# Attention with keys that carry minus the softmax scale: the masked minimum is the exponential's bias

## The edit

The scale moves into the keys, with a minus sign: into the copies out of PSUM (memory, indexer and context keys) and into the ropes (the other two mixers' keys), where two tensor products become products with a scalar and a tensor. The mask constants turn positive and the row maximum becomes a row minimum. Without a sink the minimum is the bias of the exponential; with a sink one instruction combines the two. The exponential's scale is -1.

```diff
--- before.py
+++ after.py
@@ -73,7 +73,7 @@
     def put(name, a):
         c[:, CCOL[name]:CCOL[name] + a.shape[1]] = a
 
-    ge, le, gt = (np.where(ok, 0.0, NEG).astype(np.float32) for ok in (k >= q, k <= q, k > q))
+    ge, le, gt = (np.where(ok, 0.0, -NEG).astype(np.float32) for ok in (k >= q, k <= q, k > q))
     for name, a in (("ge", ge), ("ge2", ge), ("le", le), ("le2", le), ("gt", gt)):
         put(name, a)
     put("ident", np.eye(P, dtype=np.float32))
@@ -387,7 +387,7 @@
             return buf[64 * j:64 * j + 64, c, t * P:(t + 1) * P]
 
         def mem_steps(l):
-            return [dict(nh=2, nk=256, mask=None, scale=0.125, sink=None,
+            return [dict(nh=2, nk=256, mask=None, sink=None,
                          qk=[(j * S, q_tile(QM, c, j, t), MK[l][64 * j:64 * j + 64, c, :]) for j in range(2)],
                          pv=[[(MV[l][:, kb_, (2 * c + j) * 64:(2 * c + j + 1) * 64]) for kb_ in range(2)] for j in range(2)],
                          out=[(64 * j, 64, t) for j in range(2)])
@@ -396,12 +396,12 @@
         am_range = add_steps(mem_steps(0), ROWT, [whole(8), whole(9)])
         a_range = add_steps(
             [dict(nh=1, nk=(t + 1) * P, mask=cst("le", P) if t == 0 else PICK[:, t - 1, 0:(t + 1) * P],
-                  scale=128 ** -0.5, sink=None,
+                  sink=None,
                   qk=[(0, AQ[:, h, t * P:(t + 1) * P], AK[:, h, 0:(t + 1) * P])],
                   pv=[[AV[:, kb_, h * P:(h + 1) * P] for kb_ in range(t + 1)]], out=[(0, P, h % 4)])
              for t in range(ROWT) for h in range(A_HEADS)], 4, [heads_of_tile(t, h4) for t in range(ROWT) for h4 in range(2)])
         b_range = add_steps(
-            [dict(nh=2, nk=min(t + 1, 2) * P, mask=cst("le", P) if t == 0 else cst("gt", 2 * P), scale=0.125,
+            [dict(nh=2, nk=min(t + 1, 2) * P, mask=cst("le", P) if t == 0 else cst("gt", 2 * P),
                   sink=par("sink_b", 2 * c, 2),
                   qk=[(j * S, q_tile(BQ, c, j, t),
                        BK[64 * j:64 * j + 64, c // 4, max(t - 1, 0) * P:(t + 1) * P]) for j in range(2)],
@@ -430,7 +430,7 @@
                 return [*(CV[:, b, cols] for b in loc), *(CVX[:, b, cols] for b in range(2)), *(CV[:, b, cols] for b in tail)]
 
             n = len(loc) + 2 + len(tail)
-            return dict(nh=2, nk=n * P, mask=cst(mask, n * P), scale=0.125, sink=par("sink_c", 2 * c, 2),
+            return dict(nh=2, nk=n * P, mask=cst(mask, n * P), sink=par("sink_c", 2 * c, 2),
                         qk=[(2 * j * S + b * P, q_tile(CQ, c, j, t), keys(j)[b]) for b in range(n) for j in range(2)],
                         pv=[vals(j) for j in range(2)], out=[(64 * j, 64, t) for j in range(2)])
 
@@ -659,7 +659,8 @@
                     for n in range(st["nh"]):
                         sm = probs_of(s, n)
                         src = sm if st["mask"] is not None else ps[:, scores_at(s, n):scores_at(s, n) + W]
-                        last = nc.scalar.activation(sm, src, ACT.Exp, bias=ST[:, s % 2, 2 + n:3 + n], scale=st["scale"],
+                        low = n if st["sink"] is None else 2 + n
+                        last = nc.scalar.activation(sm, src, ACT.Exp, bias=ST[:, s % 2, low:low + 1], scale=-1.0,
                                                     accum_out=ST[:, s % 2, 4 + n:5 + n])
                         if st["sink"] is not None:
                             last = nc.scalar.activation(ST[:, s % 2, 6 + n:7 + n], st["sink"][:, n:n + 1], ACT.Exp,
@@ -765,7 +766,7 @@
                     if name == "memkv":
                         act.wait_ge(memkv.done, 2 * u + c + 1)
                         dst = (MV if u % 2 else MK)[u // 2]
-                        nc.scalar.activation(dst[:, c, :], bank(i % 2, 0, 256), ACT.Copy).then_inc(memkv.free, 1)
+                        nc.scalar.activation(dst[:, c, :], bank(i % 2, 0, 256), ACT.Copy, scale=1.0 if u % 2 else -0.125).then_inc(memkv.free, 1)
                 if p in AFTER_PAIR:
                     hi_split(AFTER_PAIR[p])
                 if p in (6, 7):
@@ -787,10 +788,10 @@
             def rank_copy(n):
                 if n < 8:
                     act.wait_ge(uk.done, n + 1)
-                    nc.scalar.activation(AK[:, n, :], bank(n % 2), ACT.Copy).then_inc(uk.free, 1)
+                    nc.scalar.activation(AK[:, n, :], bank(n % 2), ACT.Copy, scale=-(128 ** -0.5)).then_inc(uk.free, 1)
                     act.wait_ge(uk.free, n + 1)
 
-                    nc.scalar.activation(AK[0:32, n, :], KROPE[0:32, :], ACT.Copy).then_inc(qkv_ready, 1)
+                    nc.scalar.activation(AK[0:32, n, :], KROPE[0:32, :], ACT.Copy, scale=-(128 ** -0.5)).then_inc(qkv_ready, 1)
                     return
                 if n == 8:
                     act.wait_ge(qkv_ready, 9)
@@ -870,7 +871,7 @@
             ph = PH["ctx"]
             next_hi(ph, 0, 0)
             act.wait_ge(ph.done, 1)
-            nc.scalar.activation(CKX[:], bank(0, 0, MEM), ACT.Copy).then_inc(ph.free, 1)
+            nc.scalar.activation(CKX[:], bank(0, 0, MEM), ACT.Copy, scale=-0.125).then_inc(ph.free, 1)
             for t in range(2):
                 act.wait_ge(ph.done, t + 2)
                 nc.scalar.activation(CVX[:, t, :], bank(1 + t, 0, P), ACT.Copy).then_inc(ph.free, 1)
@@ -982,7 +983,7 @@
 
             ropes = []
 
-            def rope(src, dst, cos, sin, half, done, count, n=P, swapped=None):
+            def rope(src, dst, cos, sin, half, done, count, n=P, swapped=None, scale=1.0):
 
                 if swapped == "bank":
                     sw = bank(7)[0:n, :]
@@ -997,8 +998,12 @@
                 if half == 16:
                     mask = [(i + 16) % 32 for i in range(32)]
                 step(nc.vector.stream_shuffle(sw, src, mask))
-                step(nc.vector.tensor_tensor(sw, sw, sin[0:n, :], ALU.mult))
-                step(nc.vector.tensor_tensor(dst, src, cos[0:n, :], ALU.mult))
+                for out, given, table in ((sw, sw, sin), (dst, src, cos)):
+                    if scale == 1.0:
+                        step(nc.vector.tensor_tensor(out, given, table[0:n, :], ALU.mult))
+                    else:
+                        step(nc.vector.scalar_tensor_tensor(out=out, in0=given, scalar=scale, in1=table[0:n, :],
+                                                            op0=ALU.mult, op1=ALU.mult))
                 nc.vector.tensor_tensor(dst, dst, sw, ALU.add).then_inc(done, 1)
 
             def attend(rng, between=None):
@@ -1017,19 +1022,18 @@
                     for n in range(st["nh"]):
                         src = ps[:, scores_at(s, n):scores_at(s, n) + W]
                         if st["mask"] is None:
-                            ins = nc.vector.tensor_reduce(o[:, n:n + 1], src, AX.X, ALU.max)
+                            ins = nc.vector.tensor_reduce(o[:, n:n + 1], src, AX.X, ALU.min)
                         else:
                             ins = nc.vector.tensor_tensor_reduce(
-                                probs_of(s, n), src, st["mask"], 1.0, PICKED,
-                                ALU.add, ALU.max, o[:, n:n + 1])
-                    step(ins)
+                                probs_of(s, n), src, st["mask"], 1.0, -PICKED,
+                                ALU.add, ALU.min, o[:, n:n + 1])
                     nh = st["nh"]
                     if st["sink"] is None:
-                        nc.vector.tensor_scalar(o[:, 2:2 + nh], o[:, 0:nh], -st["scale"], None, ALU.mult).then_inc(max_ready, 1)
+                        ins.then_inc(max_ready, 1)
                     else:
-                        step(nc.vector.scalar_tensor_tensor(out=o[:, 8:8 + nh], in0=o[:, 0:nh], scalar=st["scale"],
-                                                            in1=st["sink"], op0=ALU.mult, op1=ALU.max))
-                        nc.vector.tensor_scalar(o[:, 2:2 + nh], o[:, 8:8 + nh], -1.0, None, ALU.mult).then_inc(max_ready, 1)
+                        step(ins)
+                        nc.vector.scalar_tensor_tensor(out=o[:, 2:2 + nh], in0=st["sink"], scalar=-1.0, in1=o[:, 0:nh],
+                                                       op0=ALU.mult, op1=ALU.min).then_inc(max_ready, 1)
 
                 def probs(s):
                     st, W = steps[s], steps[s]["nk"]
@@ -1222,7 +1226,7 @@
                 step(nc.vector.max(M8[:], acc))
                 step(nc.vector.match_replace(acc, M8[:], acc, PICKED))
                 if last:
-                    step(nc.vector.tensor_scalar(acc, acc, PICKED / 2, NEG, ALU.is_gt, ALU.mult))
+                    step(nc.vector.tensor_scalar(acc, acc, PICKED / 2, -NEG, ALU.is_gt, ALU.mult))
 
             def pair_sum(p):
                 t, c = PAIRS[p]
@@ -1246,7 +1250,7 @@
             for t in range(1, ROWT):
                 acc = PICK[:, t - 1, :]
                 step(nc.vector.memset(acc[:, 0:t * P], 0.0))
-                step(nc.vector.tensor_copy(acc[:, t * P:(t + 1) * P], cst("le", P)))
```

(9 more changed lines are left out.)

## What the kernel has to compute

```python
s = jnp.einsum('bnqhgd,bnkhd->bnhgqk', qb, kk).astype(jnp.float32) * scale
...
s = jnp.where(mask[None, :, None, None], s, NEG_INF)
m = jnp.max(s, axis=-1)
if sink is not None:
    sk = sink.astype(jnp.float32)[None, None, :, :, None]
    m = jnp.maximum(m, sk)
p = jnp.exp(s - m[..., None])
l = jnp.sum(p, axis=-1)
if sink is not None:
    l = l + jnp.exp(sk - m)
p = p / l[..., None]
o = jnp.einsum('bnhgqk,bnkhd->bnqhgd', p, vv.astype(jnp.float32))
```

## The kernel as it stood

| what | value |
|---|---|
| median of 3 runs | 2236.97 us (2235.26 to 2238.47) |
| profiled execution, span | 2236.31 us, 2234.5 us |
| TensorE matmul busy | 2037.2 us (91%) |
| VectorE busy | 1132.5 us (51%), 2106 instructions |
| ScalarE busy | 678.0 us (30%), 1071 instructions |
| mean granted TensorE clock | 0.957 |

### Its profile

How to read it: one execution, slowest core, us unless ns; L and a number is a source line. 1 busy time by engine, 2 the same in 40 slices (tenths; PEclk the granted TensorE clock), 3 DMA queues, 4 the chain that set the end, 5 groups by cost and what they waited for, 6 DMA issues and landing times.

```text
span 2234.5 us, 26112 instructions
## 1 busy us (share of the span) xinstructions
PE 2037.2 (91%) x9716; PEld 1619.9 (72%) x9716; DVE 1132.5 (51%) x2106; ACT 678.0 (30%) x1071; POOL 864.7 (39%) x648
## 2 busy tenths in 40 slices
PE   4989789999999979999999999779998978999997
PEld 3766467787788766567888888568876757888886
DVE  7778873535733867655335333373333446312334
ACT  4242562321122235543211221224444222212211
POOL 4343004445644731124446445132221423444442
PEclk9999999999999989999999999699999989999998
DMA  4222002423522520013226223121120212223321
GB/s 161 80 86 86 13 13 79 150 96 114 214 94 89 203 94 13 24 48 132 106 76 218 103 84 109 60 76 57 57 76 1 94 57 76 88 78 116 104 71 71
DMA packets 32064, 199.16 MB, mean 89 GB/s; under 512 B 3681, under 2 KB 3809, under 8 KB 14049
## 3 DMA queue, kind: packets, MB, share of 16 engines
q1 hardware_dynamic: 27072, 166.74, 21.3%
q10 hardware_dynamic: 4896, 31.15, 3.9%
HBM read 195.78 MB, written 2.10 MB: 89 GB/s over the span
## 4 chain that ended last, share of the span: by engine, by line
PE 50%; DVE 5%; ACT 1%; issue 1%; POOL 1%; DVEq 0%; ACTq 0%
PE psum L1409 43%; PE psum L1431 2%; PE psum L1595 1%; PE psum L1532 1%; PE psum L1560 1%; PE psum L1577 1%; DVE work L970 1%; PE psum L1831 1%; DVE work L974 1%; POOL w_lo L557 1%; DVE h_lo L953 1%; DVE xT L965 0%; DVE work L959 0%; DVE work L948 0%; PE psum L1523 0%
## 5 line engine op out<-in xcount | busy, mean ns | idle before, releaser
L557 POOL TENSOR_TENSOR w_lo<-raw,w_hi 128x512 fp32r<-128x512 f32 (+2 forms) x640 | 856.2, 1367 | 1340.9 <-ACT w_hi L587 1340.9
L1409 PE MATMUL psum<-h_hi,w_hi 128*128 128x512 f32 x1560 | 615.6, 395 | 11.7 <-DVE a_q L1002 4.5
L1409 PE MATMUL psum<-h_hi,w_lo 128*128 128x512 f32 x1560 | 612.5, 393 | 0.0
L1409 PE MATMUL psum<-h_lo,w_hi 128*128 128x512 f32 x1560 | 612.1, 392 | 0.0
L587 ACT ACTIVATE w_hi<-raw 128x2048 fp32r<-128x2048 f32 (+2 forms) x176 | 301.5, 1713 | 584.5 <-PE psum L1409 488.8
L1409 PEld LDWEIGHTS psum<-h_hi,w_hi 128*128 128x128 f32 x1560 | 294.8, 189 | 85.1 <-issue 14.8
L1409 PEld LDWEIGHTS psum<-h_hi,w_lo 128*128 128x128 f32 x1560 | 294.5, 189 | 63.8 <-issue 2.4
L1409 PEld LDWEIGHTS psum<-h_lo,w_hi 128*128 128x128 f32 x1560 | 294.7, 189 | 62.6 <-issue 2.3
L1409 PE MATMUL psum<-g_hi,w_hi 128*128 128x512 f32 x528 | 207.0, 392 | 8.5 <-issue 5.0
L1409 PE MATMUL psum<-g_lo,w_hi 128*128 128x512 f32 x528 | 205.6, 389 | 0.0
L1409 PE MATMUL psum<-g_hi,w_lo 128*128 128x512 f32 x528 | 205.5, 389 | 0.0
(11 more groups left out here) (273 smaller groups left out, 2488.7 us busy)
## 6 DMA issues: line engine op xcount, KB each, us to landing
raw<-w_up SPq DMA_DIRECT2D x66, 1024.0 KB, 4.8
raw<-w_dn SPq DMA_DIRECT2D x48, 704.0 KB, 4.1
mod_w<-w_mod ACTq DMA_DIRECT2D x24, 1024.0 KB, 4.9
raw<-w_c_in SPq DMA_DIRECT2D x13, 1024.0 KB, 4.8
raw<-w_b_in SPq DMA_DIRECT2D x7, 1024.0 KB, 4.8
raw<-w_a_idx SPq DMA_DIRECT2D x5, 1024.0 KB, 5.5
raw<-w_a_out SPq DMA_DIRECT2D x8, 640.0 KB, 3.9
raw<-w_b_out SPq DMA_DIRECT2D x8, 640.0 KB, 3.8
```

The lines of the kernel that those rows point to most:

```text
L557: ins = nc.gpsimd.tensor_tensor(LO[slot][:, a:z], RAW[slot][:, a:z], HI[slot][:, a:z].bitcast(F32), ALU.subtract)
L1409: ins = nc.tensor.matmul(out, l, r, start=(k == 0 and m == 0), stop=(k == n - 1 and m == 2))
```

## Timing with the edit

The kernel needs nearly the same time, 0.46% less.

The changed kernel takes 2225.54 us (median of 5 runs, 2225.14 to 2227.79), the kernel before 2235.65 us in the same comparison: ratio 0.9954, 95% interval 0.9943 to 0.9966. The profiled execution has a span of 2223.3 us, against 2234.5 us.

A forecast was written before the change was run, and what follows sets the result against it. The prediction took the vector engine to bound the picking steps and TensorE's products to hide most other savings. Gains of 1.6, 1.6, 1.8 and 0.8 us, less 0.5, made about 5.3 us: 2231.6 us, range 2226 to 2235.5.

The forecast's parts named there:

- The sum of the direct gains: Attention stretches: 1.6, 1.6, 1.8 and 0.8 us, together 5.8 us, less 0.5 us for the ropes, about 5.3 us.
- The first eight steps: First mixer, steps with top-key picks: bound by the vector engine, gaining 8 x 0.2 = 1.6 us.
- The 32 steps of indexer attention: First mixer after the picks: TensorE waits only briefly for the probabilities, gaining 32 x 0.05 = 1.6 us.
- The second mixer's filled steps: Second attention stretch: these steps run behind TensorE's weight products, so the saving is off the path, no gain counted.
- the third's first twelve: Third attention stretch, first twelve steps: they run behind TensorE's weight products, no gain counted.
- The end of the second stretch: Some twelve unfilled steps, TensorE 19.80 of 25 us busy: gaining 12 x 0.15 = 1.8 us.
- The last four steps of the third stretch: End of the third mixer's attention: gaining 4 x 0.2 = 0.8 us.
- The scaled ropes of the keys: Key ropes: instruction count unchanged, with 0.5 us allowed as a cost.
- The forecast of faster: Whole kernel: faster by over 0.2%, chance 0.55.
- The case against: TensorE sets the first mixer, ScalarE the second's end; only 2.4 us less 0.5 gained, about 2235 us; within 0.2%: 0.41.

## Afterwards

### Why the prediction was wrong

The main cause of the 10.1 us (2235.65 to 2225.54 us) is the instruction taken out of each attention step, acting twice. With the scaled keys but as many instructions as before the kernel took 2236.42 us, ratio 0.9999. Directly, by shorter waits, it gives 5 to 7 us: with products whose result is overwritten keeping TensorE busy in its waits in both kernels, so that its clock is nearly the same, the three stretches of attention differ by 5.2 us, and an estimate over all timed runs gives 6 to 7 us. The rest is TensorE's clock, which fell to half (1.2 GHz) less often behind its waits. That such falls cost time is shown: the kernel before, with nothing changed but TensorE kept busy in those waits, already came to 2230.0 us. Why the clock held behind waits that were only 0.2 us shorter is not shown.

- **The sum of the direct gains was 5.3 us, and 5.2 us were measured at like clock: right in total by luck, wrong in its terms.** The forecast gave the first stretch 3.2 us, the second 1.8 and the third 0.8, less 0.5 for the ropes; at like clock they gave 0.1, 3.5 and 1.6 us. The first would have been about 1.3 us, but in that execution TensorE's clock rose later at its start: the fifth reciprocal came 28.3 us into the stretch, not 27.1.
- **The first eight steps, in which VectorE also picks the top keys, counted as bound by VectorE, 8 x 0.2 us: this step failed.** VectorE's reciprocals of the fifth and the eighth step start 16.14 us apart before and after, and those of the fifth and the eleventh (261.61 and 287.04 us before, 262.33 and 287.76 us after) 25.43 us both times. A busy share of 35 in 40 us did not make VectorE the limit.
- **The 32 steps of indexer attention behind them, 1.6 us: about right.** From the twelfth step of the first stretch to its end they took 48.2 us without the change and 47.0 us with it, TensorE kept busy in both.
- **"The second mixer's filled steps" (those with weight products of TensorE between them) and the third's first twelve "run behind TensorE's weight products" and gain nothing: this step failed.** The saved instruction of a step with a sink was priced at its usual 0.17 us, although the trace of before had a mean of 0.42 us and a longest of 1.23 us. Beside GpSimd's subtractions it took up to about 1.2 us. At the start of the second stretch TensorE waited 1.89 us for it, and 0.67 us afterwards, for the combination that is left; at the start of the third, where it took 1.19 us, the wait fell from 3.22 to 2.00 us. At the two long waits inside the second stretch nearly nothing was won (3.34 to 3.15 us, 3.46 to 3.24 us), as the normalization then waits for GpSimd in its place.
- **The end of the second stretch, without weight products between its steps, 1.8 us, was too high:** the last 14 steps went from 32.7 to 31.9 us, 0.8 us. The last four steps of the third stretch, 0.8 us, gave 0.4 us at like clock.
- **The scaled ropes of the keys, 0.5 us, cost nothing measurable:** with the scaled keys alone the ratio was 0.9999 with an interval of 0.999 to 1.0009.
- **Missing from the sum: TensorE's clock.** All terms were taken at the clock of before, though the profile before had 0.87 in one window of 40 us. Behind three waits of 3.3, 3.5 and 2.0 us in the second stretch, before the change, the granted clock was 0.66, 0.66 and 0.83 over 10 us; a weight product takes 0.63 us at half clock (1.2 GHz) and 0.39 us at full (2.4 GHz). After, behind waits of 3.15, 3.24 and 1.30 us, it was 0.83, 1.00 and 1.00. In the profiled pair the stretches are 14.4 us shorter, of which the 5.2 us at like clock leave 9.2 us for the clock, and 3.2 us were lost outside them. Over all timed runs the time at half clock, from each run's mean granted clock and span, fell from 184.8 to 177.1 us: 3 to 4 us of the gain, as an estimate, if a third to a half of it counts. The Trainium skill (TensorE: Matmul & The Clock Gate, section HAM oscillation) says that gaps between products bring the clock down and that the next products pay for it; the runs agree where it fell (0.63 us for a product, not 0.39), but it did not fall behind each gap of this length.

The forecast of faster was right; the time lies 0.5 us under the range and the gain is nearly twice the forecast. The case against, in which TensorE and ScalarE swallow most of it and 2235 us remain, did not come about; of the two terms that it kept, the picking steps gave nothing and the last four steps 0.4 us.

How the gain divides stays uncertain by a few us. With the instruction taken out of the steps without a sink alone the kernel gained nothing (2236.1 us), and with it taken out of the steps with a sink alone 5.3 us (2230.61 us). Why these do not add up to 10.1 us is not shown. Two things differ between the profiled executions apart from the waits: the clock, which with the sink steps alone fell behind waits of the same 3.1 and 3.2 us as in the changed kernel, and the start of the first attention stretch, between 234.1 and 238.1 us.

### What to carry to other kernels

- Where a tiny VectorE instruction stands between two engines, look at its longest time and at what GpSimd does then, not only at the median. If several such instructions stand in a row beside a GpSimd burst, taking one out may only move the wait to the next.
- A wait of TensorE can cost more than its length: here half clock followed some of them. Read the granted clock in the windows behind each wait before a gain is summed up. A few products whose result nobody reads, put into a wait that can't be avoided, gave 5.9 us here (2235.92 to 2230.0 us) with the softmax unchanged.

### What the runs showed of the hardware that was not expected

- A 128x2 VectorE instruction (the negation of two numbers per partition) takes 0.17 us alone and up to 1.19 to 1.23 us beside GpSimd's 128x512 subtractions of about 1.35 us each. Two 128x128 normalizations in a row beside them took 2.21 us, not the 0.48 us of the same pair elsewhere.
- The clock does not follow the length of a wait alone: behind one of 2.0 us it fell in the kernel before, behind one of 3.24 us in the changed kernel it did not. With the instruction taken out of the steps with a sink alone, TensorE waited the same 3.24 us and the clock did fall (0.83 over 10 us); that kernel ran from 2225 to 2237 us.
